# Making half of the last low parts of the weights with an adding transfer instead of the vector engine

### What does this kernel compute?

```python
        h = rms_norm_2(x, norm_mlp_g[l])
        x = x + jnp.square(jax.nn.relu(h @ w_mlp_up[l])) @ w_mlp_down[l]
    return rms_norm_2(x, final_g)
```

### Which lines change?

In the 28 slabs 756 to 783, the 14 odd ones (757, 759, ... 783; `m` = 0 to 13 in the code) get their low half in another way. ScalarE writes, besides `WH`, a second rounded copy with the sign turned, into one of two buffers `NEG_HIGH`. GpSimd then starts a transfer that reads the slab from the weights in DRAM once more and adds it onto that buffer: raw minus rounded, the low half. TensorE waits for its end (`low_summed`) and multiplies by `NEG_HIGH` instead of `WL`. VectorE no longer subtracts there; it writes one column of `q_var` so that `lo_ready` keeps counting. From the third on, ScalarE may write a buffer only when TensorE has used the slab four before (`subs_used`).

```diff
+        NEG_HIGH = view("NEG_HIGH", [P, 2, SUB], s_at + 4 * 56 * T, F32R)
...
-            def take_sub():
+            def take_sub(j=0, summed=None):
 
                 pe.wait_ge(lo_ready, sub.value + 1)
-                return sub.base % AHEAD, sub.base % RING
+                if summed is not None and sub.base >= n_subs - 27 and sub.base % 2:
+                    n = (sub.base - (n_subs - 27)) // 2
+                    pe.wait_ge(low_summed[n % 2], 16 * (n // 2 + 1))
+                    return sub.base % AHEAD, NEG_HIGH[:, n % 2]
+                return sub.base % AHEAD, WL[:, sub.base % RING]
...
                             pe.wait_ge(lo_ready, sub.value + i + 1)
+                            if i % 2:
+                                m = (sub.base + i - (n_subs - 27)) // 2
+                                pe.wait_ge(low_summed[m % 2], 16 * (m // 2 + 1))
+                                low = NEG_HIGH[:, m % 2]
                             for k in range(2):
                                 highs(slot, j, h, k)
...
                     act.activation(WH[:, slot], RAW[:, full], ACT.Copy).then_inc(hi_ready, 1)
+                    if summed is not None and sub.base % 2:
+                        m = (sub.base - (n_subs - 27)) // 2
+                        if m >= 2:
+                            act.wait_ge(subs_used, sub.value - 3)
+                        act.activation(NEG_HIGH[:, m % 2], RAW[:, full], ACT.Copy, scale=-1.0)\
+                           .then_inc(neg_ready, 1)
...
                     dve.wait_ge(hi_ready, sub.value + 1)
+                    if summed is not None and sub.base % 2:
+                        dve.tensor_copy(q_var[:, 0, (n_subs - 1 - sub.base) // 2:(n_subs - 1 - sub.base) // 2 + 1], ones[:, 0:1]).then_inc(lo_ready, 1)
+                        sub.add()
+                        continue
...
+            for m in range(14):
+                pool.wait_ge(neg_ready, m + 1)
+                pool.dma_start(NEG_HIGH[:, m % 2, :], w_in[n_subs - 27 + 2 * m], accum_op=ALU.add)\
+                    .then_inc(low_summed[m % 2], 16)
```

More of the change, by code:

```diff
@@ L406, in build @@
         out_ready, out_done, last_squares = sem("out_ready"), sem("out_done"), sem("last_squares")
+        neg_ready, low_summed = sem("neg_ready"), [sem("low_summed0"), sem("low_summed1")]
         xt_ready, xt_taken, gain_last, last_rs = sem("xt_ready"), sem("xt_taken"), sem("gain_last"), sem("last_rs")
@@ L501, in gemm @@
                     for j in group:
-                        wl = WL[:, take_sub()[1]].rearrange("p (k n) -> p k n", k=4)
+                        wl = take_sub()[1].rearrange("p (k n) -> p k n", k=4)
                         for k in range(4):
@@ L513, in gemm, with by_token @@
                             tick(2 + j // 2)
-            def by_token(R2=G2, n=8, k0=0, first=None, tiles=None, after={}, last=False):
+            def by_token(R2=G2, n=8, k0=0, first=None, tiles=None, after={}, last=False, summed=None):
                 ps = GP[:, open_block() % 2].rearrange("p (h n) t -> p h (n t)", h=2)
@@ L528, in highs, with lows @@
                     return held(1, h, w, j, k)
-                def lows(slot, j, h):
-                    w = WL[:, slot].rearrange("p (k n) -> p k n", k=2)
+                def lows(low, j, h):
+                    w = low.rearrange("p (k n) -> p k n", k=2)
                     for k in range(2):
@@ L545, in by_token @@
                     mm.then_inc(highs_used, 1)
-                    _, low = take_sub()
+                    _, low = take_sub(j, summed)
                     for h in range(2):
@@ L556, in by_token @@
                         for i in range(LAST_SUBS):
-                            j, slot, low = n - LAST_SUBS + i, (sub.base + i) % AHEAD, (sub.base + i) % RING
+                            j, slot, low = n - LAST_SUBS + i, (sub.base + i) % AHEAD, WL[:, (sub.base + i) % RING]
                             pe.wait_ge(lo_ready, sub.value + i + 1)
+                            if i % 2:
+                                m = (sub.base + i - (n_subs - 27)) // 2
+                                pe.wait_ge(low_summed[m % 2], 16 * (m // 2 + 1))
+                                low = NEG_HIGH[:, m % 2]
                             for k in range(2):
@@ L608, in gemm_pair @@
                         wh = WH[:, slot].rearrange("p (k n) -> p k n", k=2)
-                        wl = WL[:, low].rearrange("p (k n) -> p k n", k=2)
+                        wl = low.rearrange("p (k n) -> p k n", k=2)
                         for k in range(2):
@@ L778, in _ @@
                 wh = WH[:, slot].rearrange("p (g k n) -> p g k n", g=2, k=2)
-                wl = WL[:, low].rearrange("p (g k n) -> p g k n", g=2, k=2)
+                wl = low.rearrange("p (g k n) -> p g k n", g=2, k=2)
                 for g in range(2):
@@ L860, in lru_gates @@
                         c = slice((4 * gate + n) * P, (4 * gate + n + 1) * P)
-                        high, mm = three(gate_sums(gate, n), WH[:, slot, c], WL[:, low, c], XC2[:, 4 * half + n],
+                        high, mm = three(gate_sums(gate, n), WH[:, slot, c], low[:, c], XC2[:, 4 * half + n],
                                    start=(n % 2 == 0), stop=True)
@@ L908, in _ @@
                     gemms(2, H2)
[L909 to L912, removed]
+                by_token(first=28 + 8 * g, summed=(0 if g == 3 else None))
+                for q in range(1, 4):
+                    by_token(last=(g == 3 and q == 3), summed=(8 * q if g == 3 else None))
         @block.scalar
@@ L920, in _, with splits @@
             rounds = [(sub, 16), (blk, 4), (used, 16)] + [(c, 16 * 2) for c in raw]
-            def splits(n, tick=None):
+            def splits(n, tick=None, summed=None):
                 for j in range(n):
@@ L1297, in _ @@
             for q in range(ROUNDS):
-                splits(min(8, n_subs - sub.base))
+                splits(min(8, n_subs - sub.base), summed=8 * q)
                 blk.add()
@@ L1907, in _ @@
                     last_gain(q - 1)
-            splits(n_subs - sub.base)
+            splits(n_subs - sub.base, summed=8 * (ROUNDS - 1))
             dve.wait_ge(psum_free, blk.value)
```

### What did one profiled run look like?

How to read it: one execution, slowest core, us unless ns; L and a number is a source line. 1 busy time by engine, 2 the same in 40 slices (tenths; PEclk the granted TensorE clock), 3 DMA queues, 4 the chain that set the end, 5 groups by cost and what they waited for, 6 DMA issues and landing times.

```text
span 2284.6 us, 34350 instructions
## 1 busy us (share of the span) xinstructions
PE 2272.6 (99%) x12450; PEld 1950.4 (85%) x12450; DVE 1508.6 (66%) x1797; ACT 1186.0 (52%) x1605; POOL 123.1 (5%) x98
## 2 busy tenths in 40 slices
PE   9999999999999999999999999999999999999998
PEld 8888888888898888898888888888888888888887
DVE  8778877776767556789555555677655655655555
ACT  6446844588754445566444444444544544543543
POOL 0004022000012000000000000012000000000000
PEclk9999999999999999999999999999999999999999
DMA  7455555455446554556656665555565565565564
GB/s 258 174 180 170 185 175 191 164 174 174 166 157 230 176 192 157 180 180 219 234 192 194 193 193 191 186 175 203 184 202 176 192 205 184 184 207 182 191 203 139
DMA packets 117521, 428.97 MB, mean 188 GB/s; under 512 B 13391, under 2 KB 13671, under 8 KB 116888
## 3 DMA queue, kind: packets, MB, share of 16 engines
q1 hardware_dynamic: 114048, 415.29, 53.9%
q0 software_dynamic: 2688, 11.62, 1.5%
q10 hardware_dynamic: 664, 0.36, 0.1%
HBM read 425.04 MB, written 2.18 MB: 187 GB/s over the span
## 4 chain that ended last, share of the span: by engine, by line
PE 98%; ACT 1%; DMA 0%; DVE 0%; issue 0%; SPq 0%; DVEq 0%; ACTq 0%
PE GP L496 37%; PE GP L522 34%; PE GP L505 19%; PE PT L642 1%; PE LOG L662 1%; PE GP L453 1%; PE OP L680 1%; PE GP L454 1%; PE GP L455 1%; PE GP L582 1%; ACT WH L930 0%; PE GP L591 0%; DMA X<-x_dram 0%; PE LOG L733 0%; PE OP L691 0%; PE PT L461 0%
## 5 line engine op out<-in xcount | busy, mean ns | idle before, releaser
L1324 DVE TENSOR_TENSOR WL<-RAW,WH 128x1024 fp32r<-128x1024 f32 x784 | 970.4, 1259 | 468.4 <-ACT WH L930 464.6
L930 ACT ACTIVATE WH<-RAW 128x1024 fp32r<-128x1024 f32 x784 | 817.6, 1057 | 621.4 <-PE GP L522 385.8
L496 PE MATMUL GP<-H,WH 128*128 128x512 f32 x3168 | 745.7, 391 | 0.2 <-ACT WH L930 0.2
L496 PEld LDWEIGHTS GP<-H,WH 128*128 128x128 f32 x3168 | 586.8, 188 | 121.7 <-issue 2.4
L505 PE MATMUL GP<-H,WL 128*128 128x256 f32 x3168 | 401.9, 284 | 0.0
L505 PEld LDWEIGHTS GP<-H,WL 128*128 128x128 f32 x3168 | 393.4, 191 | 9.0 <-issue 1.3
L522 PE MATMUL GP<-WH,G 128*128 128x512 f32 x1280 | 316.9, 389 | 0.0
L522 PEld LDWEIGHTS GP<-WH,G 128*128 128x128 f32 x1280 | 240.1, 188 | 49.6
L522 PE MATMUL GP<-WH,H 128*128 128x512 f32 x896 | 222.2, 390 | 0.0
L522 PEld LDWEIGHTS GP<-WH,H 128*128 128x128 f32 x896 | 167.6, 188 | 34.5
L522 PE MATMUL GP<-WL,G 128*128 128x512 f32 x640 | 171.7, 389 | 0.0
(11 more groups left out here) (259 smaller groups left out, 1479.2 us busy)
## 6 DMA issues: line engine op xcount, KB each, us to landing
RAW<-w_dram SPq DMA_DIRECT2D x784, 512.0 KB, 4.4
B<-bias_rows POOLq DMA_DIRECT2D x14, 512.0 KB, 6.0
GATE_B<-gates_dram POOLq DMA_DIRECT2D x3, 1024.0 KB, 7.6
X<-x_dram SPq DMA_DIRECT2D x4, 512.0 KB, 7.8
y_dram<-Y SPq DMA_DIRECT2D x4, 512.0 KB, 3.1
GAIN<-final_dram POOLq DMA_DIRECT2D x1, 1024.0 KB, 5.0
ONEHOT<-onehot_dram ACTq DMA_DIRECT2D x1, 148.5 KB
small<-small_dram ACTq DMA_DIRECT2D x1, 90.0 KB, 9.1
```

What stands on the lines that cost most here:

```text
L496: mm = pe.matmul(ps[:, n], wh[:, k, n * P:(n + 1) * P], R2[:, k0 + order[4 * j + k]], start=(j == 0 and k == 0), stop=False, skip_group_ch ...
L930: act.activation(WH[:, slot], RAW[:, full], ACT.Copy).then_inc(hi_ready, 1)
L1324: dve.tensor_tensor(WL[:, low], RAW[:, low], WH[:, sub.base % AHEAD].bitcast(F32), ALU.subtract)\
```

### How fast was the old version?

| | us |
|---|---|
| median of 3 runs | 2286.32 |
| span of the profiled execution, first to last instruction | 2284.6 |
| what lies around the span, as the difference to the median | 1.7 |
| TensorE busy in the span | 2272.6 (99%) |
| VectorE busy | 1508.6 (66%) |
| ScalarE busy | 1186.0 (52%) |
| GpSimd busy | 123.1 (5%) |

### What happened to the run time?

The kernel needs nearly the same time, 0.22% more.

The changed kernel takes 2291.57 us, the median of 15 runs (2289.28 to 2294.70), against 2286.31 us (2286.09 to 2286.97, also 15). The ratio is 1.0022, with a 95% interval of 1.0015 to 1.0030: slower by 5.3 us in the medians, just over the prediction's 0.2%. The interval shows a slowdown clear of the noise, but it reaches to both sides of that line. The spread has grown from 0.9 to 5.4 us. The profiled execution of the changed kernel has a span of 2289.9 us, 5.3 more than before, so it stands for the median well.

The account below looks back on a forecast made before the run. The prediction took TensorE, busy for 99% of the span, as the bound. Span 2284.6 + 0 (vector engine, ScalarE, regular slabs) + 3.0 (last slabs) = 2287.6, with 1.7 around it 2289.3 us; range 2287.5 to 2301.

Parts of the forecast that it names:

- one stall at the last slabs: TensorE waits for slab 783's transfer, 3.0 us with 0.3 at slab 781 inside it; chance 56%.
- a rival with a landing above 7.2 us at the end or 8.5 before: Long adding transfers stall the last slab, or regular slabs too: slower by more than 0.2%, examples +8.3 and +17.9; chance 40%.
- TensorE bounds the stage; the relief and the copies are worth 0: In the stage, TensorE never waits, so fewer vector engine subtractions and 14 more ScalarE copies each change the time by 0.
- Slack of 8.5 us, 5.3 us and 2.6 us: Time from negated copy's end to TensorE's use: regular slabs 8.5 us, slab 781 5.3, slab 783 2.6.
- The copy ends at 2266.65: Slab 783's negated copy on ScalarE ends then; the first pass wants the slab at 2269.25, leaving 2.6 us.
- D = 5.6 at the end: An adding transfer takes 5.6 us from issue to landing at slab 783, between 5.0 and the median 6.0.
- Nothing in the regular slabs: Slabs 757 to 779 cost 0, since a landing of 5.6 us is far below their 8.5 us.
- 391 of 408 GB/s: DMA engines from 2195 to 2255 us, counting the destination too: 391 GB/s against 408 with all busy; just fits.
- The clock: Within the slower rival, a long stall could drop the granted clock to 0.50 and slow the second pass by up to 5.6 us.
- The sum: Whole kernel: span 2284.6 plus 3.0 for the last slabs, other terms 0, is 2287.6; 2289.3 with 1.7 around the span.

Follow-up runs that it names:

- e4: Changed kernel with the fourteen transfers left out and TensorE waiting for the negated copy instead: 2286.36 us, ratio 0.9999.
- e10: Changed kernel with four buffers and semaphores, each negated copy one slab earlier, those of 781 and 783 two: 2286.43 us, ratio 1.0000.
- e2: Changed kernel with adding transfers only for slabs 781 and 783, the twelve regular ones subtracted by the vector engine again: 2291.15 us, ratio 1.0018.
- e9: e2 with the eleven added matmuls of e6 ahead of TensorE's wait for slab 783: 2289.70 us.
- e1: Changed kernel with slabs 781 and 783 subtracted by the vector engine again, twelve adding transfers staying: 2287.17 us, ratio 1.0003.
- e5: Changed kernel with its fourteen adding transfers made plain, the addition left out: 2287.51 us.
- e6: Changed kernel with eleven more matmuls, results unused, right ahead of TensorE's wait for slab 783: 2290.36 us.

### Why the prediction came out as it did

The forecast was 2289.3 with a range of 2287.5 to 2301.0; measured is 2291.57, inside, and on the slower side of the 0.2% line, for which it gave 0.40. The mechanism of the forecast, one stall at the last slabs, is there at the size forecast (3.1 to 3.3 us against 3.0), but it alone would have stayed below 2290.9. The range went up to 2301 for a rival with a landing above 7.2 us at the end or 8.5 before, and at the end it was 5.4. That the number lies inside for the clock and the regular rounds is in part luck.

- *TensorE bounds the stage; the relief and the copies are worth 0.* Right, alone (e4: 2286.36) and in e10.
- *Slack of 8.5 us, 5.3 us and 2.6 us.* Right but for a small term. "The copy ends at 2266.65" was taken as the issue. The chain shows 0.30 us from the copy's end to the issue and 0.14 us from landing to the first matmul. A copy also starts a little sooner than reckoned. In the changed kernel the slacks from issue to use, less the 0.14, are 8.2 (2220.91 - 2212.58 - 0.14), 5.0 and 2.3.
- *D = 5.6 at the end.* Measured 5.4 in the changed kernel, 5.2 to 5.4 in e2. The two errors nearly cancel: forecast 3.0; 5.4 - 2.3 = 3.1 in the changed kernel's profile, 3.2 to 3.3 by e2 and e9. Taking a plain 1024 KB transfer (5.0) as the nearest row was a good guess; the runs show what the addition costs, not that reading the destination is why.
- *Nothing in the regular slabs.* Mis-sized: the same D = 5.6 was used there, but under traffic the landings are 5.3 to 8.4 us, at times 8.9 (e1), for 8.2 us of slack. This costs 0.75 us in the median and 1.8 in the slowest run (e1). The prediction's own sum had the DMA engines at 391 of 408 GB/s, and that is where a landing with idle DMA engines no longer serves as the price.
- *The clock.* It stood only in the rival, for long stalls ("stayed at 1.00 for more than 3 us and then fell to 0.50"). This was the step that failed in the forecast's sum, which had it at nothing. A pause with 2.4 us idle was enough in some half of the runs, at a price of 1.7 us (e2, e9), so the median got it.
- *The sum* from the runs: 3.3 (wait, e9) + 0.75 (regular rounds, e1) + 1.7 (clock, where it falls) = 5.7, against 5.3 measured. The clock falls in only about half of the runs, and medians need not add, so the sum is not expected to be exact.

What an addition does to the rate is seen best in the two windows of e5 and e2 above, with nothing beside the transfer: 0.52 MB in 1.7 us of 16 engines' time, 302 GB/s, against 178 GB/s in 3.0 us. Over all fourteen the pages give the same comparison under traffic. Here are the rows of GpSimd's queue before, with plain transfers (e5) and with adding ones (the changed kernel):

```profile
q0 software_dynamic: 2688, 11.62, 1.5%
...
q0 software_dynamic: 4704, 18.96, 2.7%
...
q0 software_dynamic: 4704, 18.96, 3.3%
```

The fourteen plain ones add 7.34 MB and 1.2% of the span, some 27 us, 270 GB/s; the adding ones 1.8%, 41 us, 178 GB/s. The Trainium skill, "Collectives: The Full Stack", section "The bandwidth ceiling: the fold count and why AG ≠ RS ≠ AR", gives about half the rate of a copy to a collective's step that adds, since it reads two sources. The trace agrees in the direction, but not in the whole size: 178 against 302 alone and against 270 in the stage, so the adding transfer has 0.6 to 0.7 of the plain one's rate.

### What carries over to other kernels?

Work taken off an engine that nobody waits for gains nothing, and the transfer that replaces it has a longer way to its use than the instruction had: count the slack from the last thing that the transfer needs to the first instruction behind its wait, at the place where steps are shortest (here the last four slabs), not in the steady state. Take its landing from rows with the traffic that it will itself add. When it is late, start it earlier (a buffer more, a copy one slab sooner: e10) before making it cheaper.

### What was not expected of the hardware?

- The granted clock can fall behind a pause of TensorE of 2.4 us idle, and it falls after TensorE has begun again (from 1.00 at 2273.0 to 0.50 at 2274.0, the pause having ended at 2272.84). It does not always do so: behind a pause of 2.3 us idle it stayed at 1.00 in e2's profile. In e2 six of eleven runs lie 1.7 us above the others; with the pause filled by matmuls, none of eleven (e9). So unneeded matmuls made the median of a kernel 1.2 to 1.5 us lower (e6, and e9 against e2).
- An adding transfer of 512 KB from DRAM lands 1.8 us later than a plain one with nothing beside it (5.3 against 3.5), and the DMA engines move it at 178 GB/s instead of 302.
- With the DMA engines at a share of 1.0, the landing of one and the same transfer varies between executions by more than 2 us (slab 757's: 5.8 us in the changed kernel, 8.5 in e1, whose programs are the same up to there). What varies it was not found.
